# A reordered prologue in an eight-core transformer kernel: padded modulation rows, ada columns by feature half, bias tiles spread over two products

## The edit

x is loaded in four tiles on ACT's queue, ahead of the small constants, and scaled by its reciprocal root mean square on ACT instead of DVE. `ada_w` is taken in the order of `ADA_ORDER`, shift and scale of features 0 to 511 first, and the first half of the latent weights is loaded between the two groups of four pieces. `c` is padded to 32 columns (`c_pad`), so each ada product fills all 128 rows of its bank and one ACT copy evacuates it, where four copies of one row each did. The latent product starts with features 0 to 3; the ada products, columns and transposes of features 4 to 7 stand between its first banks. Bias tiles 0 to 2 run before it, 3 to 8 in its second half, 9 to 15 inside the q product. Every fourth step goes to POOL (32 of 128; 23 before), and the ring of steps holds 24 (16 before). There is a fifth `raw` buffer, and a later weight slot over `qpe`/`kpe`. The lambda and sine work moves to other places.

```diff
-RAW = 4
+RAW = 5
-STEP_RING = 2 * BIAS_GROUPS
-N_BIAS, EARLY_BIAS = SEQ // 32, 7
-BIAS_RING = 8
+STEP_RING = 3 * BIAS_GROUPS
+N_BIAS, EARLY_BIAS, MID_BIAS = SEQ // 32, 3, 9
+BIAS_RING = 4
+ADA_ORDER = (0, 1, 4, 5, 2, 3, 6, 7, 8, 9, 10, 11)
...
-    fills = ([("ada", a) for a in range(N_SS)] + [("half", h) for h in range(b_end)]
+    fills = ([("ada", a) for a in range(HK)] + [("half", 0)] + [("ada", a) for a in range(HK, N_SS)]
+             + [("half", h) for h in range(1, b_end)]
...
+    OVER_PE = slots("pe", pe_at, N_PIECES)
...
-        if RAW <= n < N_SS:
-            slot = (*W_HI, *W_LO)[n - RAW]
...
-        return st % 8 == 7 or (st % 8 == 3 and st < BIAS_GROUPS * EARLY_BIAS)
+        return st % 4 == 3
...
@@ POOL
-        pool_steps(0, 24)
+        pool_steps(0, 12)
         rsqrt(4)
-        pool_steps(24, 128)
+        pool_steps(12, 24)
+        pool.wait_ge(s("h1_lo"), 4)
+        pool_steps(24, 40)
+        pool.wait_ge(s("h1_lo"), KT)
+        pool_steps(40, 88)
         rsqrt(8)
+        pool_steps(88, 128)
         rsqrt(32)
...
@@ PE
-                last = pe.matmul(bank[MOD_BANKS[a // 2]][32 * k:32 * k + 1, :], c_act[:, HK * (a % 2) + k:HK * (a % 2) + k + 1],
-                                 w[:, k, :], start=(a % 2 == 0), stop=(a % 2 == 1), skip_group_check=True)
+                last = pe.matmul(bank[MOD_BANKS[a // 2]][32 * k:32 * k + 32, :], c_pad[:, HK * (a % 2) + k, :], w[:, k, :],
+                                 start=(a % 2 == 0), stop=(a % 2 == 1), skip_group_check=True)
...
+        modulation(0)
         bias_products(0)
-        modulation(0)
-        bias_products(1)
         modulation(1)
-        modulation(2)
...
+        pe.wait_ge(s("xn1_ready"), 4)
+        h1_tiles(0, 4)
+        modulation(2)
+        modulation_columns(0)
+        bias_products(1)
+        modulation(3)
         bias_products(2)
...
         def beside_latents(i, j):
             if (i, j) == (0, 1):
+                for a in range(HK, N_SS):
+                    if a % 2 == 0:
+                        pe.wait_ge(s("h1_lo"), a // 2 - 1)
+                    modulation(a)
+            elif (i, j) == (0, 2):
                 pe.wait_ge(s("bias_evacuated"), EARLY_BIAS)
+                modulation_columns(2)
+                modulation_columns(3)
+                h1_tiles(4, 6)
+            elif (i, j) == (0, 3):
+                h1_tiles(6, KT)
+            elif i == 1 and j:
+                for m in (2 * j + 1, 2 * j + 2):
+                    bias_products(m)
+        def beside_queries(i, j):
...
+            if i or j:
+                bias_products(MID_BIAS - 1 + 4 * i + j)
+            if (i, j) == (1, 3):
+                latent_transposes()
...
-        pe.wait_ge(s("h1_lo"), KT)
-        pe.wait_ge(s("bias_evacuated"), N_BIAS)
-        gemm(B[1], H1h, H1l, before_bank=lambda i, j: (i, j) == (1, 1) and latent_transposes())
+        gemm(B[1], H1h, H1l, before_bank=beside_queries)
...
@@ ACT
+        for t in range(TT):
+            act.dma_start(X[:, t, :], A["x"][t * P:(t + 1) * P, :]).then_inc(s(f"tile_loaded{t}"), 16)
...
+        act.wait_ge(s("rstd_ready"), 1)
+        for t in range(TT):
+            act.activation(X[:, t, :], X[:, t, :], ACT.Copy, scale=rstd[:, t:t + 1]).then_inc(s("xn1_ready"), 1)
...
-            for k in range(HK):
-                ins = act.activation(mod_row[32 * k:32 * k + 1, CH * i:CH * i + CH],
-                                     bank[MOD_BANKS[i]][32 * k:32 * k + 1, :], ACT.Copy)
-            ins.then_inc(s("mod_row"), 1)
+            c0 = CH * (ADA_ORDER[2 * i] // 2)
+            act.activation(mod_row[:, c0:c0 + CH], bank[MOD_BANKS[i]][:, :], ACT.Copy).then_inc(s("mod_row"), 1)
...
@@ DVE
+        modulation_of(0)
+        lo_upto(1)
+        for f in range(HK):
+            feature_rows_lo(f)
         ...  # angles
-        dve_steps(40, 56)
...
+        dve_steps(24, 48)
+        modulation_of(1)
+        lo_upto(2)
+        for f in range(HK, KT):
+            feature_rows_lo(f)
+        dve_steps(48, 64)
         lo_upto(3)
-        dve_steps(112, 128)
+        dve_steps(64, 88)
         lo_upto(4)
...
+        dve_steps(88, 104)
         dve.wait_ge(freed["act"], B[0]["free_at"])
         ...  # squares of the latent
         mean_squares(0, 8, MKVR)
+        dve_steps(104, 112)
         rsqrt()
         ...  # normed latent
         lo_upto(5)
+        dve_steps(112, 128)
```

More of the change, by code:

```diff
@@ L504, in build @@
     act_line, dve_line, pool_line = sem("act_line"), sem("dve_line"), sem("pool_line")
-    MOD_BANKS = (0, 3, 6, 3)
-    MOD_COLS_BANK = (0, 0, 0, 3)
+    MOD_BANKS = (0, 1, 4, 5)
+    MOD_COLS_BANK = (0, 0, 4, 4)
     MIXED_ORDER, MIXED_BANK = (0, 1, 2, 4, 5, 6, 7, 3), (0, 1, 2, 5, 4, 5, 6, 7)
-    H1_BANK = (4, 5, 6, 7, 4, 5, 6, 7)
+    H1_BANK = (4, 5, 6, 7, 6, 7, 5, 4)
     H_BANK = (4, 5, 6, 7, 0, 1, 2, 3)
@@ L519, in bias_bank @@
     def bias_bank(m):
-        return bank[(1 if m < EARLY_BIAS else 4) + m % 2]
+        return bank[2 + m % 2 if m < EARLY_BIAS else 6 + m % 2 if m < MID_BIAS else 3]
     N_IN = 9
+    N_LATER = 6
     def by_pool(st):
-        return st % 8 == 7 or (st % 8 == 3 and st < BIAS_GROUPS * EARLY_BIAS)
+        return st % 4 == 3
     def steps_before(m):
@@ L601, in _ @@
                 sp.wait_ge(s("branch_out"), 1)
+            elif slot in OVER_PE:
+                sp.wait_ge(s("trd"), 20)
             elif slot in OVER_D:
@@ L634, in _ @@
             sp.dma_start(dst, src).then_inc(slot_loaded[slot], 16)
[L635 to L641, removed]
         sp.wait_ge(s("out_ready"), 1)
@@ L818, in modulation_columns @@
             pe.wait_ge(s("mod_row"), i + 1)
-            for f in range(4 * i, 4 * i + 4):
+            f0 = 4 * (ADA_ORDER[2 * i] // 2)
+            for f in range(f0, f0 + 4):
                 last = pe.matmul(bank[MOD_COLS_BANK[i]][:, f:f + 1], mod_row[:, f * P:(f + 1) * P], ones[:, 0:1],
@@ L824, in bias_products @@
         def bias_products(m):
-            if m >= 2:
+            if m > MID_BIAS:
+                pe.wait_ge(s("bias_evacuated"), m)
+            elif m >= 2:
                 pe.wait_ge(s("bias_evacuated"), m - 1)
@@ L839, in h1_tiles @@
             for f in range(a, b):
-                if f >= 4:
-                    pe.wait_ge(s("h1_lo"), f - 3)
+                if f in (4, 5):
+                    pe.wait_ge(s("h1_lo"), f - 1)
+                elif f == 6:
+                    pe.wait_ge(s("mod_row"), 4)
+                elif f == 7:
+                    pe.wait_ge(s("mod_read"), 2)
                 transposed(X, f, bank[H1_BANK[f]]).then_inc(s("tr1"), 1)
+        modulation(0)
         bias_products(0)
-        modulation(0)
+        modulation(1)
+        pe.wait_ge(s("x_in"), 16 * N_LATER)
+        pe.wait_ge(s("xn1_ready"), 4)
+        h1_tiles(0, 4)
+        modulation(2)
+        pe.wait_ge(s("tri_copied"), 1)
+        modulation_columns(0)
         bias_products(1)
-        modulation(1)
-        modulation(2)
+        modulation(3)
         bias_products(2)
[L851 to L857, removed]
-        modulation_columns(1)
[L859 to L868, removed]
+        modulation_columns(1)
+        pe.wait_ge(s("mod_read"), 1)
         def latent_transposes():
@@ L890, in latent_products, with beside_keys @@
             pe.matmul(bank[b0 + 3][:, :], latT[:, 2, tk], wuv[:, :], start=True, stop=True).then_inc(s("lat_mm"), 1)
-        LATER_BIASES = ((), (), (7,), (8,), (9,), (10, 11), (12, 13), (14, 15))
         def beside_latents(i, j):
             if (i, j) == (0, 1):
-                pe.wait_ge(s("bias_evacuated"), EARLY_BIAS)
[L897 to L901, removed]
+                for a in range(HK, N_SS):
[3 more added lines that the diff above has]
+            elif (i, j) == (0, 2):
+                pe.wait_ge(s("bias_evacuated"), EARLY_BIAS)
+                modulation_columns(2)
[7 more added lines that the diff above has]
+        def beside_queries(i, j):
+            if (i, j) == (0, 1):
+                pe.wait_ge(freed["act"], B[0]["free_at"])
+            if (i, j) == (0, 2):
+                pe.wait_ge(s("bias_evacuated"), MID_BIAS)
+            if i or j:
+                bias_products(MID_BIAS - 1 + 4 * i + j)
+            if (i, j) == (1, 3):
+                latent_transposes()
+        def beside_keys(i, j):
+            if j == 2:
+                latent_products(i, 1, B[1])
+            elif (i, j) == (0, 3):
+                pe.wait_ge(s("bias_evacuated"), N_BIAS)
         gemm(B[0], H1h, H1l, ready=(s("h1_lo"), 0), before_bank=beside_latents)
-        pe.wait_ge(s("h1_lo"), KT)
-        pe.wait_ge(s("bias_evacuated"), N_BIAS)
-        gemm(B[1], H1h, H1l, before_bank=lambda i, j: (i, j) == (1, 1) and latent_transposes())
+        gemm(B[1], H1h, H1l, before_bank=beside_queries)
         pe.wait_ge(s("latT_ready"), 3)
-        gemm(B[2], H1h, H1l, before_bank=lambda i, j: j == 2 and latent_products(i, 1, B[1]))
+        gemm(B[2], H1h, H1l, before_bank=beside_keys)
```

(128 more changed lines are left out.)

27 lines of the change are left out of this document (12 added, 15 removed).

## The program it belongs to

```python
mod = silu(c) @ ada_w + ada_b                  # c: 1024, ada_w: 1024 x 3072
shift, scale, gate = split(mod, 3)
h = rms_norm(x, norm_g) * (1 + scale) + shift  # 512 x 1024
proj = h @ w_in                                # latent (448 columns), q, k, v, gate
bias = rel_bias[bucket(positions - qpos)]      # 512 x 512 for each of 4 heads
lam = exp(sum(l0 * l1)) - exp(sum(l2 * l3)) + lam_init
...                                            # two kinds of attention, output, second block, MLP
```

## Where the time went without the edit

| | before |
|---|---|
| median of 3 runs | 776.0 us |
| the profiled execution's own time | 775.21 us |
| its span (slowest core; cores 766.0 to 773.4) | 773.4 us |
| PE, DVE, ACT, POOL busy | 702.5, 345.7, 233.0, 189.1 us |
| DMA | 150.31 MB, mean 194 GB/s |

### Its profile

How to read it: one execution, slowest core, us unless ns; L and a number is a source line. 1 busy time by engine, 2 the same in 40 slices (tenths; PEclk the granted TensorE clock), 3 DMA queues, 4 the chain that set the end, 5 groups by cost and what they waited for, 6 DMA issues and landing times.

```text
span 773.4 us, 9388 instructions; the slowest of 8 cores (766.0 to 773.4 us)
## 1 busy us (share of the span) xinstructions
PE 702.5 (91%) x3820; PEld 428.9 (55%) x3820; DVE 345.7 (45%) x651; ACT 233.0 (30%) x416; POOL 189.1 (24%) x93
## 2 busy tenths in 40 slices
PE   1777888999999999999998899999999999999965
PEld 0245567777887465575756565555556756543321
DVE  5789953532786658964234314011402008711000
ACT  0654242332315666662102332011110116611000
POOL 4642700202027994300223222022210000000000
PEclk9888999999999999999999899999999999999999
DMA  7997241122140343008624658758796898999995
GB/s 178 334 299 241 86 143 62 54 73 92 60 143 17 109 150 97 28 1 275 214 76 135 208 201 271 245 200 277 235 327 210 284 311 271 346 327 341 340 319 195
DMA packets 53588, 150.31 MB, mean 194 GB/s; under 512 B 4609, under 2 KB 6305, under 8 KB 53546
## 3 DMA queue, kind: packets, MB, share of 16 engines
q1 hardware_dynamic: 46168, 137.00, 54.0%
q10 hardware_dynamic: 7378, 12.71, 5.1%
HBM read 144.98 MB, written 4.46 MB: 193 GB/s over the span
## 4 chain that ended last, share of the span: by engine, by line
PE 68%; issue 12%; DVE 10%; ACT 4%; DMA 4%; SPq 1%; ACTq 1%; POOL 0%; POOLq 0%; DVEq 0%
PE psum L768 31%; PE psum L1076 9%; PE psum L975 3%; DVE steps L1967 2%; PE psum L1279 2%; PE psum L1019 2%; DMA raw<-in_w_in 2%; DMA sq_scr<-in_k_tri 2%; PE psum L967 2%; PE psum L833 2%; PE psum L951 2%; PE psum L942 1%; PE psum L1259 1%; PE psum L950 1%; DVE AM L2174 1%
## 5 line engine op out<-in xcount | busy, mean ns | idle before, releaser
L675 POOL TENSOR_TENSOR rstd<-stat,neg_half 128x1 f32<-128x1 f32 (+5 forms) x17 | 29.1, 1714 | 376.5 <-DVE stat L2065 222.2
L768 PE MATMUL psum<-w_hi,h_hi 128*128 128x512 f32 (+1 forms) x256 | 103.4, 404 | 0.0
L768 PE MATMUL psum<-w_lo,h_hi 128*128 128x512 f32 (+1 forms) x256 | 99.8, 390 | 0.0
L768 PE MATMUL psum<-w_hi,h_lo 128*128 128x512 f32 (+1 forms) x256 | 99.7, 389 | 0.0
L664 POOL TENSOR_TENSOR w_lo<-raw,w_hi 128x2048 fp32r<-128x2048 f32 x12 | 55.1, 4596 | 155.2 <-DVE w_hi L1896 155.2
L1076 PE MATMUL psum<-raw,h_own 128*64 128x512 f32 x256 | 60.9, 603 | 1.7 <-DMA raw<-in_w_in 1.7
L768 PEld LDWEIGHTS psum<-w_hi,h_hi 128*128 128x128 f32 x256 | 48.5, 189 | 18.6 <-issue 8.8
L689 POOL TENSOR_SCALAR steps<-keys,thr 128x512 bf16<-128x512 f32 x23 | 47.7, 2084 | 41.5 <-PE psum L833 34.3
L1967 DVE TENSOR_SCALAR steps<-keys,thr 128x512 bf16<-128x512 f32 x105 | 53.8, 583 | 0.7 <-PE psum L833 0.7
L768 PEld LDWEIGHTS psum<-w_hi,h_lo 128*128 128x128 f32 x256 | 48.5, 189 | 10.1 <-issue 1.0
L768 PEld LDWEIGHTS psum<-w_lo,h_hi 128*128 128x128 f32 x256 | 48.3, 189 | 9.9
(11 more groups left out here) (457 smaller groups left out, 1243.0 us busy)
## 6 DMA issues: line engine op xcount, KB each, us to landing
raw<-in_w_in SPq DMA_DIRECT2D x50, 1024.0 KB, 7.3
raw<-in_ada_w SPq DMA_DIRECT2D x8, 1024.0 KB, 6.9
raw<-in_w_out SPq DMA_DIRECT2D x5, 1024.0 KB, 6.2
bias_scratch<-bias_out ACTq DMA_DIRECT2D x16, 256.0 KB, 5.7
raw<-in_w_kT SPq DMA_DIRECT2D x4, 1024.0 KB, 8.8
raw<-in_w_sc_proj SPq DMA_DIRECT2D x4, 1024.0 KB, 6.2
slot_v<-in_w_down SPq DMA_DIRECT2D x4, 1024.0 KB, 19.5
bias<-bias_scratch ACTq DMA_DIRECT2D x12, 256.0 KB, 2.9
```

The source lines that it names most:

```text
L675: pool.tensor_tensor(rstd[:, a:a + n], stat[:, a:a + n], neg_half[:, 0:n], ALU.pow).then_inc(s("rstd_ready"), 1)
L768: last = pe.matmul(out, lhs, rhs, start=(i == 0 and k == 0 and a == 0), stop=(i == c["halves"] - 1 and k == HK - 1 and a == 2))
```

## Expected

The prediction took a chain of a load queued behind x and VectorE's work, not TensorE, to bound the start. It took 11 us for q's earlier end and 3 us for buffers: 776 - 14 = 762 us, range 749 to 775.

## On the chip

Change in run time: +1.1%.

The changed kernel takes 783.95 us (median of 4 runs, 781.72 to 785.56) against 775.64 us for the kernel before: 1.0109 times as long, 95% interval 1.0076 to 1.0141. The profiled execution took 783.97 us and its slowest core spans 782.0 us, 8.6 us more than before. Six further kernels ran later, four of them on one chip and two on another; their times are given as ratios to the kernel before on the same chip. Executions in which one die ran slower at a lower granted clock, as the kernel before did in its 792 us, are left out of the ratios.

A forecast was written before the change was run, and what follows sets the result against it.

The forecast's parts named there:

- an earlier end of the q product: Start of the kernel, up to the end of the q product: that end comes 7 to 11 us earlier, taken as 11 us.
- deeper weight buffers: Two more weight buffers save 3 us, as DMA waits hold 4% of the chain.
- the root's wait: GpSimd's last ten steps stand behind the latent reciprocal root, so they begin near 100 us.
- TensorE is not the limit in the prologue: First 133 us: a chain bounds the start, a 13.47 us load queued behind x, then VectorE's steps, angles and modulation.
- First product near 38 us: First latent product near 38 us, features 4 to 7 near 60 us behind 18 VectorE steps, latent product's end near 82.
- The root makes the steps late: In the q product: GpSimd's last ten steps (21 us) begin near 100 us; q ends at 122 to 126 us.
- The other side: Features 4 to 7 come 14 us later than thought, q ends near 141 us, 8 us later than before; time 784 us.

## Afterwards

### Why the prediction was wrong

The measured outcome is 783.95 us, 1.1% slower; forecast was 762 us, 1.8% faster, from an earlier end of the q product and deeper weight buffers. The main cause of the loss is GpSimd's order: its last ten of 32 bias steps stand behind the reciprocal root of the latent, which needs the whole latent product; seven of the sixteen bias tiles now stand inside the q product, and they wait for those steps. PE idles 10.6 us there and then runs 6 us at a granted clock of 0.51. With only the root moved behind 24 more of the 128 steps, the kernel takes 1.0003 times the time before, against 1.0111 for a copy of the changed kernel (one buffer at another address) on the same chip.

That takes away the loss, but it brings none of the gain. By the forecast q would have ended at 113 us without the root's wait; with the root moved the k product starts at 135.55 us. Of these 22.5 us, 8.8 are q's late start (90.8 us for 82), and 3.0 its eight banks: the forecast took 2.62 us, which is a bank of the latent product with 448 columns, and q's have 512 and take 3.0 us. The transposes of the latent, left out of the sum, take 1.5 us. The rest is waits: 3.9 us for VectorE's steps, 2.7 us for the lower clock behind them, 2.4 us for the copies ahead of k.

- *TensorE is not the limit in the prologue; the chain through VectorE and GpSimd is.* Right up to the first features, and not behind them. From 44 to 90 us PE was busy 40.8 of 46 us, and behind the hole, from 118 to 138 us, 19.6 of 20.
- *First product near 38 us, features 4 to 7 near 60, latent end near 82.* Each 6 to 8 us too early: 43.7, 67.0, 89.6. I had not priced what the loads of x and of six constants do to the nine small inputs beside them, which landed at 14.4 us for 7.5. The Trainium skill says of this ("DMA: Bandwidth & Descriptors", section "Issuing engines are not separate DMA queues") that loads started by different engines run on the same 16 DMA engines and interleave; the trace agrees (14.4 us for 7.5). With those ten loads held back until the inputs had landed, VectorE started at 8.5 us, but x was scaled no earlier (27.4 us against 24.9) and the last feature came at 70.4 us. So the late inputs stand at the head of the chain, but none of the runs brought the milestones forward, and they are not the cause of the loss: with the root moved it went although the inputs landed at 16.3 us.
- *The root makes the steps late: they begin near 100 us, take 21 us, and q ends at 122 to 126.* The mechanism was the right one, its size was off, and this is the step that failed. The steps began at 106.7 us, 6.7 us late. More than that, I ended q with the last step. It is the first two of the ten that PE waits for, until 112.0 us, and from there PE alone needs 26.5 us: five bias tiles, five banks and the transposes, the first tile and bank at the 1.2 GHz level. 112.0 + 26.5 gives 138.5, the measured end of q, 14.4 us behind the last step. A late release counts with all the work of the waiting engine that stands behind it, not with the rest of the releasing engine's.
- *Not seen: the waits behind q.* ACT waits for the last bias store (3.5 us) ahead of copies that need none of it, and the k product starts at 140.6 us, 2 us behind q. The first two banks of k are slow again: 7.4 us where two warm ones take 5.6.
- *3 us from two more buffers, as DMA waits hold 4% of the chain.* The chain counts the whole flight of a load. Its 13.66 us for one weight piece did leave the chain, but PE had waited only 1.7 us for that load; behind the first two banks of k PE waits 11.1 us for loads in either kernel, and from there to the end the kernels differ by 0.4 us (634.4 and 634.0). The gain of the buffers alone was not measured.
- *The other side: features 4 to 7 come 14 us late, GpSimd's 22 steps and the wait between them end q near 141 us, and the time is 784 us.* That this number was met is luck. The features came 7 us late, and GpSimd's steps with the wait between them ended at 124.1 us; it was PE's own work behind them, missing here too, that carried q to 138.5.

What of the earlier latent product was real? 16.7 us at the start of q, but 9.9 us of that (seven bias tiles at 1.41 us) are only moved into q. So 6.8 us were there to win, and a hole of 10.6 us with about 2.8 us of lower clock behind it outweighs them. With the root later, x behind the inputs and the stores' wait out of the way, the kernel was 0.6% faster than before (0.9941), 4.6 us.

Steps on GpSimd also cost VectorE. In the changed kernel VectorE's steps take 0.66 us beside GpSimd's (18 in 11.86 us) and 0.40 us alone (12 in 4.84 us). The Trainium skill ("Perfetto Trace Analysis", section "Optimizing Scalar/DVE Operations") warns that these two engines share an SBUF read port, so that moving work between them might not help. The trace agrees in that VectorE's steps grow longer; it does not show the port.

### What to carry to other kernels

When work is spread into a later stage, look up each engine's program order for that work: one small instruction with a late input, placed ahead of many that are ready, holds up all of them and everyone who waits for them. What ends late is the release plus all the work that the waiting engine still has behind it, its restart at the lower clock included. And count work that is only moved: an earlier milestone is no gain by what was taken out of the stretch ahead of it.

### What the runs showed that I had not expected

- Ten loads issued by ACT beside the nine small loads of SP delayed the last of these from 7.5 to 14.4 us. With x's four taken off ACT's queue and issued behind the nine, they landed at 15.7 us still; with all ten held back, at 8.5 us.
- The spacing of the same 512-column matmuls was 227 ns before and 233 ns after on the four cores compared; on the slowest core of each the granted clock was 1.00 in both. Bringing the moving operand back to its old address did not change it.
- From the third bank of k on, over 634 us and through stretches in which the loads run at 310 to 340 GB/s, a shift of the start arrived almost unchanged: 9.0 us there, 8.6 us at the end.
